# Differential attention begun among the last stick-breaking units, with scores on half the rows of TensorE and three steps in flight

**Profiler page.** One profiled execution on the slowest core, in us unless ns is written; L12 is line 12 of the kernel. 1 busy time (PEld: TensorE's weight loads), 2 busy tenths in 40 slices (PEclk: granted clock), 3 DMA queues, 4 the chain that ended last, 5 costly groups with the idle time before them and its releaser, 6 DMA issues.

```text
span 1550.2 us, 20930 instructions
## 1 busy us (share of the span) xinstructions
PE 1507.3 (97%) x8203; PEld 1254.0 (81%) x8203; DVE 1074.0 (69%) x1609; ACT 685.3 (44%) x1174; POOL 286.2 (18%) x227
## 2 busy tenths in 40 slices
PE   4999999999999999989999999999999999999998
PEld 3888888888888897977788988888888988677677
DVE  6798688889889764269885785556634824787575
ACT  3433551322214544357774641313233525777651
POOL 0200013223232000058870020011100011100210
PEclk9999999999999999999999999999999999999999
DMA  9775257578585315230001164443332232211101
GB/s 331 245 264 181 82 203 251 182 250 294 184 296 161 107 34 173 79 107 2 2 2 56 58 227 156 164 141 117 129 109 84 84 109 68 95 55 55 55 1 55
DMA packets 108808, 203.35 MB, mean 131 GB/s; under 512 B 6041, under 2 KB 13478, under 8 KB 108710
## 3 DMA queue, kind: packets, MB, share of 16 engines
q1 hardware_dynamic: 108710, 202.01, 38.5%
HBM read 199.90 MB, written 2.10 MB: 130 GB/s over the span
## 4 chain that ended last, share of the span: by engine, by line
PE 82%; DVE 10%; DMA 2%; issue 2%; ACT 2%; SPq 1%; POOL 1%; DVEq 0%; ACTq 0%
PE PS L2168 47%; PE PS L2121 20%; DVE MACC L1299 3%; PE PS L2503 3%; DVE WL L1265 2%; PE PS L2530 2%; PE PS L2493 2%; PE PS L2692 1%; PE PS L2433 1%; PE PS L2192 1%; DMA MRAW<-in_ada_w_dram 1%; POOL MROW L497 1%; DMA X<-in_x_dram 1%; PE PS L2714 1%; PE PS L2495 1%
## 5 line engine op out<-in xcount | busy, mean ns | idle before, releaser
L731 ACT ACTIVATE WH<-RAW 128x2048 fp32r<-128x2048 f32 (+1 forms) x111 | 208.1, 1886 | 364.6 <-DMA RAW<-in_ff_w_in_dram 223.0
L1265 DVE TENSOR_TENSOR WL<-RAW,WH 128x2048 fp32r<-128x2048 f32 (+1 forms) x107 | 269.3, 2537 | 123.8 <-ACT WH L731 123.6
L497 POOL PARTITION_ALL_REDUCE MROW<-MACC x26 | 123.3, 4743 | 601.1 <-DVE MACC L1299 514.0
L2168 PE MATMUL PS<-WH,HIDh 128*128 128x512 f32 (+1 forms) x576 | 217.5, 378 | 0.0
L2168 PE MATMUL PS<-WH,HIDl 128*128 128x512 f32 (+1 forms) x576 | 217.4, 377 | 0.0
L2168 PE MATMUL PS<-WL,HIDh 128*128 128x512 f32 (+1 forms) x576 | 217.3, 377 | 0.0
L2168 PE MATMUL PS<-HTh,WH 128*128 128x512 f32 (+1 forms) x520 | 202.5, 389 | 0.2 <-DVE WL L1265 0.2
L2168 PE MATMUL PS<-HTl,WH 128*128 128x512 f32 (+1 forms) x520 | 202.4, 389 | 0.0
L2168 PE MATMUL PS<-HTh,WL 128*128 128x512 f32 (+1 forms) x520 | 202.4, 389 | 0.0
L1299 DVE SCALAR_TENSOR_TENSOR MACC<-MRAW,CS,MACC 128x512 f32<-128x512 f32 x168 | 126.3, 752 | 8.2 <-DMA MRAW<-in_ada_w_dram 0.7
L2168 PEld LDWEIGHTS PS<-WL,HIDh 128*128 128x128 f32 x576 | 108.4, 188 | 20.4
(11 more groups left out here) (343 smaller groups left out, 3023.9 us busy)
## 6 DMA issues: line engine op xcount, KB each, us to landing
MRAW<-in_ada_w_dram SPq DMA_DIRECT2D x44, 1024.0 KB, 7.5
RAW<-in_ff_w_in_dram SPq DMA_DIRECT2D x32, 1024.0 KB, 5.4
RAW<-in_ff_w_out_dram SPq DMA_DIRECT2D x32, 1024.0 KB, 5.1
RAW<-in_w_in_dram SPq DMA_DIRECT2D x16, 1024.0 KB, 5.4
MRAW<-in_w_ada_dram SPq DMA_DIRECT2D x12, 1024.0 KB, 8.7
RAW<-in_a_w_in_dram SPq DMA_DIRECT2D x8, 1024.0 KB, 9.9
MRAW<-in_kv_ada_w_dram SPq DMA_DIRECT2D x8, 1024.0 KB, 6.2
RAW<-in_kv_w_dram SPq DMA_DIRECT2D x6, 1024.0 KB, 5.2
```

What stands on the lines that cost most here:

```text
L497: pool.partition_all_reduce(MROW[:], MACC[:], P, RADD).then_inc(m_red, 1)
L731: act.activation(WH[:, wslot(u), 0:width(u)], RAW[:, u % 4, 0:width(u)], ACT.Copy).then_inc(w_hi, 1)
L1265: dve.tensor_tensor(WL[:, u % 4, 0:width(u)], RAW[:, u % 4, 0:width(u)], WH[:, wslot(u), 0:width(u)].bitcast(F32), ALU.subtract).then_inc( ...
L2168: mm = pe.matmul(po, a, b_, start=(k == 0 and i == 0), stop=(k == KT - 1 and i == len(ops) - 1), skip_group_check=len(ops) > 3)
```

**Starting point.**

| What | us |
|---|---|
| median of 3 runs | 1552.36 |
| the profiled execution: its own time | 1551.92 |
| the profiled execution: span of the trace | 1550.2 |
| TensorE busy, whole span | 1507.3 (97%) |
| VectorE busy, whole span | 1074.0 (69%) |
| ScalarE busy, whole span | 685.3 (44%) |
| one head of differential attention, start to start (1484.61 to 1493.79) | 9.18 |
| copy of a step's scaled output out of PSUM by VectorE, 128x128, 16 of them | 0.34 each |
| weights' low part by VectorE (WL<-RAW,WH), 128x2048 | 2.29 each |

**Reference program.**

```python
def _diff_attention(q1, q2, k1, k2, v, lam, slopes):
    ...
        s1 = jnp.einsum('bhqd,bhkd->bhqk', qb1, k1f) * inv + bias     # bias: slope times distance, causal
        s2 = jnp.einsum('bhqd,bhkd->bhqk', qb2, k2f) * inv + bias
        p1 = jax.nn.softmax(jnp.where(mask, s1, -jnp.inf), axis=-1)
        p2 = jax.nn.softmax(jnp.where(mask, s2, -jnp.inf), axis=-1)
        return jnp.einsum('bhqk,bhkd->bhqd', p1 - lam * p2, vf)
...
    df_o = _rmsnorm(df_o, subln_g) * (1.0 - lam_init)
    df_out = _from_blocks(df_o) * jax.nn.silu(df_g)
    mixed = jnp.concatenate([sb_out, df_out], axis=-1)
    out = mixed @ w_out
    return x + gate[:, None, :] * out
```

**Change tried.**

- Scores use rows 0 to 63 of DQ and DK for one component and rows 64 to 127 for the other; FQ and its copies go. The four slope matrices SID are made by GpSimd before the units begin.
- Scores 0 to 3, the first three steps' exponentials and differences and the first transpose are placed in the last stick-breaking unit. After it the loop runs from step 1, with three steps in flight in three pairs of PSUM banks, one bank for transposes and one for values.
- One reduction takes the largest values of both components of a step. The outputs are copied unscaled by ScalarE instead of scaled by VectorE: the first component's row sum goes, squared, into the eps of the normalisation.
- The gates' Silu moves from the last unit to step 12 on ScalarE; the two low parts of the first output weights move from VectorE to GpSimd.
- Squares and normalisation of heads 0 to 2 are done within the loop or right behind it. The stick-breaking half of the output product is placed in parts: tiles 1 and 2 behind steps 13 and 14 of the loop, tiles 0 and 3 after it.

```diff
@@ TensorE: the steps
+        def df_scores(n_):
+            h, i = n_ // TT, n_ % TT
+            L, banks = P * (i + 1), DF_BANKS[n_ % 3]
+            pe.wait_ge(d_sl, h + 1)
+            if n_ >= 3:
+                pe.wait_ge(d_ex, 2 * n_ - 4)
+            for e in range(2):
+                s = slice(HD * e, HD * e + HD)
+                pe.matmul(PS[:, banks[e], 0:L], DQ[s, h, P * i:P * i + P], DK[s, h, 0:L], start=True, stop=False,
+                          skip_group_check=True)
+            for e in range(2):
+                pe.matmul(PS[:, banks[e], 0:L], SID[h][:], MB[:, 384 - P * i:512], start=False, stop=True,
+                          skip_group_check=True).then_inc(d_sc, 1)
-            for e in range(2):
-                out_ = PS[:, (2 * n_ + e) % 4, 0:L]
-                pe.matmul(out_, FQ[:, e, P * i:P * i + P], DK[:, h, 0:L], start=True, stop=False,
-                          skip_group_check=True)
-                pe.matmul(out_, SID[:, i // 2, :], MB[:, 384 - P * i:512], start=False, stop=True,
-                          skip_group_check=True).then_inc(d_sc, 1)
...
@@ TensorE: the last unit (h = 7) and the loop
+            if h == SB_HEADS - 1:
+                pe.wait_ge(dn_n, 8)
+                pe.wait_ge(z_f, 2 * SB_HEADS - 2)
+                df_scores(0)
+            def second_scores():
+                pe.wait_ge(z_a, 3 * SB_HEADS)
+                df_scores(1)
+                df_scores(2)
-            product(kind, 2 * (h % 2), 7)
+            product(kind, 2 * (h % 2), 7, {4: second_scores} if h == SB_HEADS - 1 else {})
...
+            def first_turn():
+                pe.wait_ge(z_f, 2 * SB_HEADS)
+                df_turn(0)
+                df_scores(3)
...
-        for n_ in range(DF_STEPS + 2):
-            if n_ + 2 < DF_STEPS:
-                df_scores(n_ + 2)
-            if 1 <= n_ <= DF_STEPS:
-                df_turn(n_ - 1)
-            if n_ >= 2:
-                df_values(n_ - 2)
+        for n_ in range(1, DF_STEPS + 1):
+            if n_ + 3 < DF_STEPS:
+                df_scores(n_ + 3)
+            if n_ < DF_STEPS:
+                df_turn(n_)
+            if n_ == 1:
+                pe.wait_ge(ev_a, freed(67)[0])
+            df_values(n_ - 1)
+            if n_ == 13:
...
+                out_first(1)
+            elif n_ == 14:
+                out_first(2)
+        for h in range(3):
+            turn_output(h)
+        pe.wait_ge(d_pt, DF_STEPS)
+        out_first(0)
+        pe.wait_ge(d_o, DF_STEPS)
+        out_first(3).then_inc(w_used, 1)
@@ ScalarE
+            else:
+                for n_ in range(3):
+                    df_exps(n_)
             df_unit(2 * h)
...
             if h == SB_HEADS - 1:
-                act.wait_ge(ev_a, freed(n.group)[0] + 12)
-                act.activation(DG[:], DG[:], ACT.Silu)
+                df_copy(0)
+                df_exps(3)
             if h % 2:
                 hi_two(2 * DF_CHUNK + h + 1)
             df_unit(2 * h + 1)
...
+        for n_ in range(1, DF_STEPS + 1):
+            if n_ < DF_STEPS:
+                df_copy(n_)
+            df_out(n_ - 1)
+            if n_ + 3 < DF_STEPS:
+                df_exps(n_ + 3)
+            if n_ == 12:
+                for h in range(DF_HEADS):
+                    act.activation(DG[:, h, :], DG[:, h, :], ACT.Silu).then_inc(d_si, 1)
+            elif n_ == 14:
+                df_root(0)
+        df_root(1)
@@ VectorE
+        def negmax(n_):
+            c_ = 2 * (n_ % 3)
+            dve.wait_ge(d_sc, 2 * n_ + 2)
+            dve.tensor_reduce(SM[:, c_:c_ + 2], df_scores_in(n_), AX_X, ALU.max, negate=True).then_inc(d_nm, 1)
...
+            else:
+                dve.wait_ge(lam_c, 7)
+                for n_ in range(3):
+                    negmax(n_)
+                difference(0)
+                difference(1)
             sb_gate(h)
...
+        for n_ in range(1, DF_STEPS - 1):
+            difference(n_ + 1)
+            if n_ + 3 < DF_STEPS:
+                negmax(n_ + 3)
+            if n_ in (5, 9, 13):
+                head_sums(n_ // TT - 1)
@@ GpSimd
+        def lo(u):
+            pool.wait_ge(w_hi, u + 1)
+            pool.tensor_tensor(WL[:, u % 4, :], RAW[:, u % 4, :], WH[:, wslot(u), :].bitcast(F32), ALU.subtract
+                               ).then_inc(w_lo_out, 1)
```

More of the change, by code:

```diff
@@ L218, in program @@
     MB = at("MB", [P, 512], F32R, o_gate + 4096)
-    SID = at("SID", [P, 2, P], F32R, o_gate + 6144)
+    SID = [at(f"SID{h}", [P, P], F32R, o_gate + 6144 + 512 * h if h < 2 else o_macc + 3072 + 512 * h) for h in range(4)]
     MBF = at("MBF", [P, 512], F32, o_gate + 7168)
-    FQ = at("FQ", [P, 2, T], F32, o_macc + 4096)
-    DB = [at(f"DB{i}", [P, 512], F32, o_ht + 2048 * i if i < 4 else o_htl + 2048 * (i - 4)) for i in range(6)]
-    DT = at("DT", [P, 2, 512], F32, o_htl + 4096)
+    DB = [at(f"DB{i}", [P, 512], F32, (o_w + 16384, o_w + 26624, o_macc)[i // 2] + 2048 * (i % 2)) for i in range(6)]
+    DS = [at(f"DS{h}", [P, 512], F32, o_ht + 2048 * h) for h in range(4)]
+    DT = at("DT", [P, 2, 512], F32, o_w + 21504)
     DO = at("DO", [P, 4, 512], F32, o_hid + 16384)
@@ L267, in program @@
         "lam_in", "lam", "sq", "ss", "sd", "r", "scaled", "heads_turned", "n"))
[L268 to L271, removed]
+    d_sl, d_sc, d_nm, d_ex, d_rc, d_nr, d_t, d_pt, d_pv, d_o = (sem("d_" + n) for n in (
+        "slope", "scores", "negmax", "exp", "recip", "diff", "turned", "pt", "pv", "out"))
+    d_sq, d_ss, d_ep, d_sd, d_rs, d_on, d_ot, d_f, d_si = (sem("d_o_" + n) for n in (
+        "sq", "ss", "eps", "sd", "rs", "on", "turned", "gated", "gates"))
+    w_lo_out = sem("w_lo_out")
     pool_passed, sync_passed = sem("pool_passed"), sem("sync_passed")
@@ L301, in program, with df_scores_in @@
     DF_STEPS = DF_HEADS * TT
+    DF_BANKS, DF_TURN, DF_PV = ((0, 1), (2, 3), (5, 6)), 4, 7
+    DF_SUMS = (slice(0, 12), slice(12, 16))
+    def df_scores_in(n_):
+        a, b = DF_BANKS[n_ % 3]
+        return PS[:, a:b + 1, 0:P * (n_ % TT + 1)]
     QK_BANK = 6
@@ L612, in pool_program, with slope @@
         pool.wait_ge(pool_c, 25)
+        def slope(h):
+            pool.tensor_scalar(SID[h][:], IDENT[:], SLP[:, h:h + 1], None, ALU.mult).then_inc(d_sl, 1)
+        for h in range(2):
+            slope(h)
+        pool.wait_ge(d_sl, 2)
         pool.wait_ge(ev_a, freed(61)[0])
@@ L623, in pool_program @@
             pool.wait_ge(z_sk, 2 * h + 2)
-        def stage_df(half, head):
-            staged = (d_sa, d_sb)[half]
-            for e in range(2):
[L630 to L635, removed]
-        pool.wait_ge(z_r, 3 * SB_HEADS)
[L638 to L646, removed]
+        def lo(u):
+            pool.wait_ge(w_hi, u + 1)
+            pool.tensor_tensor(WL[:, u % 4, :], RAW[:, u % 4, :], WH[:, wslot(u), :].bitcast(F32), ALU.subtract
+                               ).then_inc(w_lo_out, 1)
+        pool.wait_ge(z_r, 3 * SB_HEADS)
+        for h in range(2, DF_HEADS):
+            slope(h)
+        pool.wait_ge(d_sl, DF_HEADS)
+        lo(2 * OUT_CHUNK)
+        lo(2 * OUT_CHUNK + 1)
     SUPER, PER = 2 * KT, 7
@@ L1144, in qk_turned, with df_exps, df_copy, df_out @@
                            ).then_inc(dn_n, 1)
+        def df_exps(n_):
+            L = P * (n_ % TT + 1)
+            act.wait_ge(d_nm, n_ + 1)
+            if n_ >= 3:
+                act.wait_ge(d_t, n_ - 2)
+            for e in range(2):
+                c_ = 2 * (n_ % 3) + e
+                total = (8 + n_, 44 + n_ % 4)[e]
+                act.activation(DB[c_][:, 0:L], PS[:, DF_BANKS[n_ % 3][e], 0:L], ACT.Exp, bias=SM[:, c_:c_ + 1],
+                               accum_out=SM[:, total:total + 1]).then_inc(d_ex, 1)
+        def df_copy(n_):
+            L = P * (n_ % TT + 1)
+            act.wait_ge(d_t, n_ + 1)
+            if n_ >= 2:
+                act.wait_ge(d_pv, n_ - 1)
+            act.activation(DT[:, n_ % 2, 0:L], PS[:, DF_TURN, 0:L], ACT.Copy).then_inc(d_pt, 1)
+        def df_out(n_):
+            h, i = n_ // TT, n_ % TT
+            act.wait_ge(d_pv, n_ + 1)
+            act.activation(DO[:, h, P * i:P * i + P], PS[:, DF_PV, 0:P], ACT.Copy).then_inc(d_o, 1)
+            if i == TT - 1:
+                act.wait_ge(d_o, n_ + 1)
+                act.activation(DS[h][:], DO[:, h, :], ACT.Square).then_inc(d_sq, 1)
+        def df_root(part):
+            c_ = DF_SUMS[part]
+            act.wait_ge(d_ep, 2 * part + 2)
+            act.activation(SM[:, 24 + c_.start:24 + c_.stop], SM[:, 24 + c_.start:24 + c_.stop], ACT.Sqrt
+                           ).then_inc(d_sd, 1)
         for part in range(2):
@@ L1958, in qk_scaled, with difference @@
             dve.tensor_tensor(t, t, r[:, :, None].to_broadcast([P, 8, HD]), ALU.mult).then_inc(dn_q, 1)
+        def negmax(n_):
+            c_ = 2 * (n_ % 3)
+            dve.wait_ge(d_sc, 2 * n_ + 2)
+            dve.tensor_reduce(SM[:, c_:c_ + 2], df_scores_in(n_), AX_X, ALU.max, negate=True).then_inc(d_nm, 1)
```

(175 more changed lines are left out.)

1 line of the change is left out of this document (added).

**Estimate beforehand.** VectorE and ScalarE were to set the steps' pace. Terms 3.4, 3.6, 22 and 8.6 gave 37.6 us; less 5.4 of output product done early, 32.2 against 44.9, hence 1539.7 us, range 1535.5 to 1545.0.

**Outcome.** Run time stayed within half a per cent, up by 0.21%.

| Kernel | median, us | kernel before in the same runs, us | ratio, 95% interval |
|---|---|---|---|
| changed | 1556.32 | 1552.61 | 1.0021 (1.0013 to 1.0028) |

The change makes the kernel slower by about 3.3 us (0.0021 of 1552.61). The steps do begin earlier, and the stretch that fills them gets shorter, but more than that was lost in two places.

What follows compares the result with a forecast made beforehand.

Steps and rivals of the forecast that it cites:

- VectorE's 36.7 us less 5.4 of scaled outputs and 2.3 of a weights' low part: VectorE's work in the 16 steps after the change: 29 us left, 1.8 us a step.
- The last four with the output matmuls among them, 8.6: End of the loop: the last four steps, with output matmuls placed among them, were to take 8.6 us.
- I count half, 2.2 us a head: Score matmuls on 64 rows: half of about 4.3 us a head saved by both halves running together, 2.2 us.
- VectorE and ScalarE then set the pace: Steps of the loop: these two engines, with waits between them, were to give 2.0 us a step against 2.3.
- 3.4 us of scores and a transpose now within the products: Before the loop: first scores and a transpose were to run within the products, 3.4 us.
- Fill and drain would go under other work: Loop's two ends: fill hidden under the last products, drain under 5.4 us of output product (24 matmuls at 0.23).
- The rival: Loop: one chain of about 3.3 us a step for sixteen steps, kernel 1555 us; no chance of its own given.
- the start and eleven steps: Loop before its last four steps: some 3.6 us at the start and eleven steps at 2.0, 22 us.

**Why the prediction was wrong.**

Forecast was 1539.7 us, faster by 12.7; measured was 1556.32 us, slower by about 3.3. Two pieces of moved work were not priced. The step that failed is the account of what the moved work costs: the low parts were counted as gone from VectorE, with no price for what GpSimd's instructions do to VectorE, and the moved Silu had no price at all. These two cost about 10 us; a saving of the 64-row scores that was three times too large, and the pace that hung on it, make up the rest.

The main cause: the change moves two subtractions of 128x2048 (the low parts of the output weights) from VectorE to GpSimd, and while they ran, 4.5 us each, two of VectorE's scalar_tensor_tensor instructions, which stand on the path of every step, took 4.46 and 4.96 us instead of 0.22 and 0.75. TensorE waited 3.13 us for the second, and its granted clock was at 0.50 for some 3.4 us ahead of this wait and for as long behind it. The low clock ahead of the wait cost nothing of its own: with only the Silu, the second cause below, put back the clock was full up to the same wait, and the wait was 4.68 us. The 46 matmuls from the first scores behind the last product to step 4's transpose took 15.42 us; the same work a head later took 7.85. With the two subtractions alone back on VectorE this stretch took 8.92 us and the kernel 1550.25 us; with them on GpSimd in 32 pieces it took 8.91 us and the kernel 1550.10 us: 5.6 and 6.5 us less than the changed kernel, by the ratios to the kernel before. The Trainium skill, "SBUF — State Buffer", section "SBUF: two separate sides", says that VectorE and GpSimd share a pair of ports as an exclusive lock, held for a whole instruction, and that a VectorE operation with two SBUF inputs contends for it with a GpSimd operation that reads SBUF. The traces agree: in a kernel changed to scores that contract over all 128 rows a reduction from PSUM (0.68 us) and a reciprocal with one input (0.15 us) ran unslowed beside GpSimd while the scalar_tensor_tensor behind them took 3.70 us, and the length of one GpSimd instruction, not the sum, set the stall.

The second cause: the Silu of the gates, moved to step 12 of the loop, brings a table load (1.28 us) and 2.19 us of work in front of the copy of step 13. TensorE waited 2.57 us, and nine of the twelve output matmuls behind it started 0.43 us apart instead of 0.23, until the clock was full again. With the Silu alone back in the last stick-breaking unit, where ScalarE idled for 3.0 us, the stretch from step 13's transpose to the first transpose of outputs took 9.90 us instead of 14.24, and the kernel 1553.21 us. With both put back it took 1546.85 us, 0.9957 (0.9943 to 0.9972) of the kernel before.

Point by point:

- "VectorE's 36.7 us less 5.4 of scaled outputs and 2.3 of a weights' low part": this step failed first. It counted the moved work as gone from VectorE and never asked what GpSimd's instruction would do to VectorE while it ran. Moving 2 x 2.29 us away cost VectorE 8.5 us of stalls (4.24 and 4.21 over the normal length).
- "The last four with the output matmuls among them, 8.6": the Silu and its table load were left out. From step 12's transpose to the first transpose of outputs passed 15.24 us with them in the loop, and 10.90 with the Silu put back (and the low parts too). The other 2.3 us are a term too small: the 24 output matmuls take 5.4 us, so the forecast left 3.2 for the transposes and value products of four steps, and about 5.5 were needed.
- "I count half, 2.2 us a head" for scores on 64 rows: mis-sized. The halves do run together: from 128 to 512 columns a step's scores with their bias grow by 0.92 us (0.70 to 1.62) against 1.56 before (0.62 to 2.18). The 0.64 that is gone is half of what the score matmuls alone grow by (two components of 0.86 us at 512 columns, three quarters of that is 1.29). But each step pays a fixed time of about 0.3 us on top; with 128 columns it is slower than before, 0.70 against 0.62. Over a head 0.9 us is left (4.68 for 5.55). With neither stall nor low clock in the way a head took 9.63 us with full rows against 8.96 with half rows, and full rows cost 1.5 us in the whole kernel by the medians and 1.9 by the ratios, whose intervals overlap, where the prediction had 8.8. The Trainium skill, "TensorEngine Tiling (Array Packing)", section "Key Properties", says that changing the tiling mode drains TensorE; a fixed time at each step, which goes in and out of 64 rows, fits that, and no run here separates the drain from other overheads.
- "VectorE and ScalarE then set the pace", 2.0 us a step: since the scores stayed long, TensorE set it. In a head of 8.94 us (2.23 a step, against 9.18 a head before) it was busy for 8.53, VectorE for 7.17 and ScalarE for 7.28. For eleven steps that is 2.5 us more than forecast.
- "3.4 us of scores and a transpose now within the products": 5.3 were measured. At the loop's price the four scores alone are 4.68 of them, again by the fixed time of each step and by half the saving gone.
- Fill and drain would go under other work: right. With the two misplaced pieces back, the stretch from the first scores behind the last product to step 4's transpose took 8.92 us instead of 19.61 before, while 5.3 us of it had moved ahead into the products. Of the 19.61, 2.93 were one wait, with a granted clock of 0.50 for some 3 us behind it.
- The rival, 3.3 us a step through one transpose bank and ScalarE's fixed order, gave nearly the measured time (1555 us) by luck, for a reason that did not occur: the steps took 2.2 us.

With low parts and Silu put back the gain is 6.7 us, about half of the forecast. The terms of the forecast's sum then measure 5.3 us (3.4 forecast) within the products, 27.3 (25.6) for the start and eleven steps, and 10.9 (8.6) for the last four: 43.5 against 37.6, and these 5.9 us are what the gain falls short by.

**What to carry to other kernels.**

Before work is moved to an idle engine, look at what its instructions hold while they run, and at who works beside it: a busy sum that falls on one engine can come back as a stall in the same place. If GpSimd has to work next to VectorE, short instructions keep the stall short. In a chain with a fixed order on ScalarE, a function of another table belongs where that engine already idles, not where the loop seems to have room; and a packed matmul that saves half of its columns' time should first be measured at the smallest size, where the fixed cost shows.

**What the runs showed that was not expected.**

- VectorE's one-column instruction was stretched from 0.22 to 4.46 us beside a GpSimd subtraction of 128x2048. In 32 pieces the same subtractions took GpSimd 14.79 instead of 9.00 us and cost VectorE 0.1 to 0.3 us an instruction.
- An idle time of 3.13 us on TensorE was followed by some 3.4 us at a granted clock of 0.50, one of 2.57 us by matmuls 0.43 instead of 0.23 us apart: the lower of the clock's two levels (1.2 and 2.4 GHz). Against the same work at full clock that adds 1.65 and 1.63 us, so that each wait cost 1.5 to 1.6 times its length.
- The clock does not follow from one wait. In the changed kernel it fell already behind two waits of 0.63 and 0.61 us, and with the Silu alone put back the same two waits left it full. With scores over 128 rows it stayed at full through waits of 1.29 and 2.56 us. No run here shows what decides it.
